# Ranking the pairs of PEER heads inside the query projection, with a shorter run of GpSimd low parts

### What is the reference?

```python
q = (x @ w_q).astype(F32).reshape(T, PEER_HEADS, PEER_DKEY)     # 8 heads, 2 x 128
s1 = jnp.einsum('thd,nd->thn', q[..., :PEER_HALF], keys1)       # 128 keys
s2 = jnp.einsum('thd,nd->thn', q[..., PEER_HALF:], keys2)
v1, i1 = lax.top_k(s1, 16)
v2, i2 = lax.top_k(s2, 16)
cand = (v1[..., :, None] + v2[..., None, :]).reshape(T, 8, 256)
cidx = (i1[..., :, None] * 128 + i2[..., None, :]).reshape(T, 8, 256)
sc, pos = lax.top_k(cand, 16)
idx = jnp.take_along_axis(cidx, pos, axis=-1)
gate = jax.nn.softmax(sc, axis=-1)
...
act = gelu(jnp.einsum('tkd,td->tk', u_tab[idx], x)) * gate
out = jnp.einsum('tk,tkd->td', act, v_tab[idx])
```

### Which lines change?

Three parts, all for the prompt tokens (`main`); the ranking of the sample tokens (`samp`) keeps its course.

1. The sums of pairs and the best 16 pairs of a head are taken inside the query projection, as soon as the head's two halves are ranked, for its two columns of tokens side by side.
2. The row offset of a pair's position was a product of 128x4096 f16 elements and a sum over it. It is now put together by fourteen operations of 128x256 elements, with some of the operands in PSUM.
3. GpSimd makes the low parts of 16 blocks of U (UA), not 20; the ungated trips of "ub" are 4, not 3 (G0), so the gating still begins at block 32. ScalarE's exponential moves from trip 4 to trip 2 of "ua".

```diff
+RECT_AT = [b for b in itertools.accumulate(c for _, r, c in RECTS for _ in range(r))]
-UA = 20
+UA = 16
-        G0 = 3
+        G0 = 4
...
+            def sums_of_head(h):
+                candidates(v, cnt, main, slice(h, 2 * PH, PH), 2)
+                cnt.wait()
+
+            def pairs_of_head(h):
+                r = main
+                hs_ = [(r.cand[:, j * PH + h, :], r.rest2[j], r.sc[:, j * PH + h], r.posu[:, j * PH + h])
+                       for j in range(2)]
+                for c, _, sc, _ in hs_:
+                    cnt.add(vv.max(sc[:, 0:8], c))
+                cnt.wait()
+                for c, _, sc, pos in hs_:
+                    cnt.add(vv.max_index(pos[:, 0:8], sc[:, 0:8], c))
+                for c, rest, sc, _ in hs_:
+                    cnt.add(vv.match_replace(rest, sc[:, 0:8], c, LOWEST))
+                cnt.wait()
+                for _, rest, sc, _ in hs_:
+                    cnt.add(vv.max(sc[:, 8:16], rest))
+                cnt.wait()
+                for _, rest, sc, pos in hs_:
+                    cnt.add(vv.max_index(pos[:, 8:16], sc[:, 8:16], rest))
+                cnt.wait()
             for b in range(2 * PH):
                 h, f = b // 2, b % 2
                 v.wait_ge(pss[L], b + 1)
                 best([(score[:, b, j * NK:(j + 1) * NK], main.val[:, f, j * PH + h], main.idu[:, f, j * PH + h],
                        main.rest[j]) for j in range(2)])
+                if f:
+                    sums_of_head(h)
+                    pairs_of_head(h)
             return best
+
+        def candidates(v, cnt, r, which, nh):
+            at = 0
+            for a0, na, nb in RECTS:
+                sh = [P, nh, na, nb]
+                cnt.add(nc.vector.tensor_tensor(
+                    r.cand[:, which, at:at + na * nb].rearrange("p h (a b) -> p h a b", a=na),
+                    r.val[:, 0, which, a0:a0 + na, None].to_broadcast(sh),
+                    r.val[:, 1, which, None, 0:nb].to_broadcast(sh), ALU.add))
+                at += na * nb

         def peer_keys_dve(v, cnt, r):
...
-            at = 0
-            for a0, na, nb in RECTS:
-                ...
+            if r is samp:
+                candidates(v, cnt, r, slice(0, nh), nh)

         def peer_pairs_dve(v, cnt, r, L):
-            for h in range(r.nh):
+            for h in range(r.nh if r is samp else 0):
...
+        def peer_row_offset_dve(v, cnt, r, pos, L):
+            vv = nc.vector
+            ts, stt = vv.tensor_scalar, vv.scalar_tensor_tensor
+            at, p_two, p_units, p_fives, p_threes = (ps[:, k // 2, r.n * (k % 2):r.n * (k % 2 + 1)] for k in range(5))
+            total, fives, threes = (r.picked[0].bitcast(F32)[:, k * r.n:(k + 1) * r.n] for k in range(3))
+
+            def past(out, a, offset):
+                return stt(out=out, in0=at, scalar=float(offset), in1=a, op0=ALU.is_ge, op1=ALU.add)
+
+            def plus(out, part, weight):
+                return stt(out=out, in0=part, scalar=float(weight), in1=total, op0=ALU.mult, op1=ALU.add)
+            v.wait_ge(pst, 2 * L + 2)
+            cnt.link(vv.tensor_copy(at, pos))
+            cnt.add(ts(total, at, float(RECT_AT[0]), float(RECTS[0][2]), ALU.is_ge, ALU.mult))
+            cnt.add(ts(p_two, at, float(RECT_AT[1]), float(RECTS[1][2]), ALU.is_ge, ALU.mult))
+            cnt.add(ts(threes, at, float(RECT_AT[4]), None, ALU.is_ge))
+            cnt.add(ts(fives, at, float(RECT_AT[2]), None, ALU.is_ge))
+            cnt.link(ts(p_units, at, float(RECT_AT[7]), 0.0, ALU.subtract, ALU.max))
+            cnt.add(plus(total, p_two, 1.0))
+            cnt.add(past(p_fives, fives, RECT_AT[3]))
+            cnt.link(past(threes, threes, RECT_AT[5]))
+            cnt.add(plus(total, p_units, 1.0))
+            cnt.link(past(threes, threes, RECT_AT[6]))
+            cnt.add(plus(total, p_fives, RECTS[2][2]))
+            cnt.link(past(p_threes, threes, RECT_AT[7]))
+            cnt.link(plus(r.row_start, p_threes, RECTS[3][2]))
+
-        def peer_first_dve(v, cnt, r):
+        def peer_first_dve(v, cnt, r, L):
...
+            if r is main:
+                peer_row_offset_dve(v, cnt, r, pos, L)
             L_(vv.tensor_copy(r.pos2, pos[:, :, None].to_broadcast([P, n, 2])))
             L_(vv.tensor_tensor(ranks2(r, ranks(r, r.past)), r.pos2[:, :, None, :].to_broadcast(pair),
                                 ranks2(r, starts[:, None, :].to_broadcast([P, n, TK])), ALU.is_ge))
+            if r is main:
+                L_(vv.tensor_tensor(heads(r, r.picked[1]), heads(r, r.past),
+                                    r.key_steps[:, :, None, :].to_broadcast(byhead), ALU.mult))
+                return
             cnt.add(vv.tensor_tensor(ranks(r, r.picked[0]), ranks(r, r.past), steps[:, None, :].to_broadcast([P, n, TK]),
                                      ALU.mult))
...
-                peer_u_act(act, L, "ua", 0, 4)
-                peer_u_act(act, L, "ua", 4, 5, exp_at=0)
+                peer_u_act(act, L, "ua", 0, 2)
+                peer_u_act(act, L, "ua", 2, 3, exp_at=0)
+                peer_u_act(act, L, "ua", 3, 4)
...
                 best = peer_topk_dve(v, cnt, L)
+                peer_pairs_dve(v, cnt, main, L)
                 peer_keys_dve(v, cnt, main)
-                peer_pairs_dve(v, cnt, main, L)
-                peer_first_dve(v, cnt, main)
+                peer_first_dve(v, cnt, main, L)
```

More of the change, by code:

```diff
@@ L1476, in peer_sample_dve @@
             elif part == 4:
-                peer_first_dve(v, cnt, samp)
+                peer_first_dve(v, cnt, samp, L)
             elif part == 5:
```

### What did one profiled run look like?

How to read it: one execution, slowest core, us unless ns; L and a number is a source line. 1 busy time by engine, 2 the same in 40 slices (tenths; PEclk the granted TensorE clock), 3 DMA queues, 4 the chain that set the end, 5 groups by cost and what they waited for, 6 DMA issues and landing times. The chain is left out here.

```text
span 2005.3 us, 48483 instructions
## 1 busy us (share of the span) xinstructions
PE 1853.6 (92%) x17692; PEld 1467.6 (73%) x17692; DVE 1648.8 (82%) x3225; ACT 1251.0 (62%) x2553; POOL 433.7 (22%) x375
## 2 busy tenths in 40 slices
PE   4469998999999999999999878989999999999998
PEld 4457677888888888888777756778888895444444
DVE  8975788788898888799777876887788987887997
ACT  8635786665655555665666657875666555666665
POOL 6311775000000122133100006760000001221330
PEclk9559999999999999999999689999999999999999
DMA  2105445555555888799755043455555567888995
GB/s 82 44 25 164 124 154 167 181 174 178 178 195 182 275 301 300 257 329 333 251 192 160 11 163 114 149 167 187 178 171 176 178 210 251 302 299 278 318 338 205
DMA packets 108056, 398.21 MB, mean 199 GB/s; under 512 B 12896, under 2 KB 13024, under 8 KB 107424
## 3 DMA queue, kind: packets, MB, share of 16 engines
q1 hardware_dynamic: 88992, 320.36, 47.7%
q0 software_dynamic: 18944, 76.33, 12.0%
HBM read 390.44 MB, written 6.19 MB: 198 GB/s over the span
## 5 line engine op out<-in xcount | busy, mean ns | idle before, releaser
L231 ACT ACTIVATE wsp<-ring 128x512 f16<-128x512 f32 x1200 | 750.6, 629 | 633.2 <-PE ps L294 477.9
L292 PE MATMUL ps<-hs,wsp 128*128 128x256 f16 (+1 forms) x2672 | 739.7, 277 | 27.9 <-POOL wsp L242 13.4
L294 PE MATMUL ps<-hs,wsp 128*128 128x256 f16 (+1 forms) x2672 | 739.4, 277 | 0.0
L293 PE MATMUL ps<-hs,wsp 128*128 128x256 f16 (+1 forms) x2672 | 739.4, 277 | 0.0
L244 DVE SCALAR_TENSOR_TENSOR wsp<-ring,wsp 128x512 f16<-128x512 f32 x624 | 417.8, 690 | 148.7 <-ACT wsp L231 147.3
L251 DVE SCALAR_TENSOR_TENSOR wsp<-ring,wsp 128x1024 f16<-128x1024 f32 x216 | 264.2, 1224 | 102.7 <-ACT wsp L231 98.3
L1796 PE MATMUL ps<-wsp,hT 128*128 128x512 f16 x1536 | 332.0, 379 | 0.0
L292 PEld LDWEIGHTS ps<-hs,wsp 128*128 128x128 f16 x2672 | 261.8, 98 | 74.0 <-POOL wsp L242 13.8
L294 PEld LDWEIGHTS ps<-hs,wsp 128*128 128x128 f16 x2672 | 261.9, 98 | 39.9
L293 PEld LDWEIGHTS ps<-hs,wsp 128*128 128x128 f16 x2672 | 262.0, 98 | 39.1
L1796 PEld LDWEIGHTS ps<-wsp,hT 128*128 128x128 f16 x1536 | 150.0, 98 | 180.8
(11 more groups left out here) (349 smaller groups left out, 2115.9 us busy)
## 6 DMA issues: line engine op xcount, KB each, us to landing
ring<-in_v SPq DMA_DIRECT2D x256, 512.0 KB, 5.2
ring<-in_ub SPq DMA_DIRECT2D x216, 512.0 KB, 3.5
ring<-in_ua SPq DMA_DIRECT2D x40, 512.0 KB, 3.5
ring<-in_wq SPq DMA_DIRECT2D x32, 512.0 KB, 3.5
ring<-in_win SPq DMA_DIRECT2D x32, 512.0 KB, 3.5
ring<-in_glu SPq DMA_DIRECT2D x16, 512.0 KB, 4.4
big<-in_hgs POOLq DMA_DIRECT2D x1, 4096.0 KB, 13.8
ring<-in_wout SPq DMA_DIRECT2D x8, 512.0 KB, 3.5
```

The lines of the kernel that those rows point to most:

```text
L231: nc.scalar.activation(wsp[:, k % 2, 0, cols], ring[:, k, cols], ACT.Copy, scale=scale).then_inc(hi_ready, 1)
L292: nc.tensor.matmul(out, w_hi, hi, start=start, stop=False, **kw)
L293: nc.tensor.matmul(out, w_hi, lo, start=False, stop=False, **kw)
L294: return nc.tensor.matmul(out, w_lo, hi, start=False, stop=stop, **kw)
```

### How long did it take before?

| | before |
|---|---|
| median of 3 runs | 2006.24 us (2005.62 to 2010.38) |
| profiled execution, its own time | 2007.0 us |
| its span in the trace | 2005.3 us |
| TensorE busy | 1853.6 us (92%) |
| VectorE busy | 1648.8 us (82%) |
| ScalarE busy | 1251.0 us (62%) |
| GpSimd busy | 433.7 us (22%) |

### What was predicted before the run?

VectorE's ranking and TensorE's supply of GpSimd blocks were taken to bind at once; both would end near 317 us, and adding four blocks back gave 328 instead of 330 us, 4 us over two layers: 2002 us, range 1995 to 2010.

### Faster or slower?

Run time went up by 0.82%.

| | before | after |
|---|---|---|
| median | 2007.17 us | 2022.95 us |
| ratio, with 95% interval | | 1.0082 (1.0069 to 1.0095) |
| span of the profiled execution | 2005.3 us | 2020.6 us |
| TensorE busy | 1853.6 us | 1858.2 us |
| VectorE busy | 1648.8 us | 1671.0 us |

The kernel became 0.8% slower, about 16 us, 8 us in each layer. The work of TensorE hardly grew; it waits more. The kernel before was run again beside the experiments, with a median of 2005.55 us; the ratios given there are to those runs, without one of 3098.88 us at a mean granted clock of 0.586.

A forecast was written before the change was run, and what follows sets the result against it.

The forecast's parts named there:

- the small sums: VectorE inside the query projection: forty small sums of pairs, estimated to cost 6 us a layer.
- The other terms of the sum: VectorE's end of ranking: 31 us taken out, 5 us added, 13 us spilled over, so 13 us earlier.
- The ranking of the pairs inside the projection: VectorE in the query projection: ranking two interleaved columns at a time, estimated at about 18 us.
- The slack of VectorE in the projection: VectorE idle 2.7 us in 10, about 13 us over 50 us, of which 11 can be used.
- spill: VectorE work moved into the query projection that does not fit its idle time there: 13 us.
- The row offset: VectorE behind the projection: product and reduction of 3.1 + 4.4 us replaced by fourteen 256-element operations, 5 us.
- the tail: VectorE's work behind the query projection, up to the ranking's end: 13 us earlier, near 317 us instead of 329.9.
- The other side: Pairs gain nothing from interleaving, sums are dear; tail ends near 324 us, TensorE waits: 2014 us; slower given 0.16.
- the bad case: VectorE's tiny sums in the projection cost 0.25 us each, part of the way to 2014 us.
- Late low parts: TensorE waits for GpSimd's low parts of U: 4 to 5 us remain a layer, from 6.7.
- TensorE's sixteen blocks: TensorE's covering blocks of U take 42 us from about 271 us, with late low parts ending about 317 us.
- a gain of 2 us: Per layer, with the four blocks added back: 328 instead of 330 us, 4 us in all.

### Why was the prediction wrong?

The forecast was 2002 us, a small gain; the kernel took 2022.95 us, 0.8% more than before.

**The main cause.** The change takes four of the twenty blocks of U, about 10.4 us of TensorE's work a layer at 2.6 us a block, from the stretch in which VectorE finishes its ranking. Counted from GpSimd's first low part of U, TensorE was through 11.9 us earlier, but the ranking ended only 4.3 us earlier. TensorE then waited 8.1 us in the first layer and 7.9 us in the second for the last instruction of the softmax; before, it had waited 0.5 us. With 20 blocks and the rest of the change kept, that wait was gone and the kernel took 2001.6 us (0.9983 of the kernel before, run beside it at 2005.55 us; 0.9973 to 0.9993). With 16 blocks and the old ranking it took 2028.54 us (ratio 1.0113). A layer adds up: 7.6 us more of this wait and about 2 us at the lower clock (below), less 1.3 us of waits for low parts, are about 8 us.

**The step that failed: the small sums.** The ranking of a head's pairs needs the sums first, so the change turns five sums of all heads into forty of 16 to 32 elements, made while GpSimd subtracts. The forecast gave them 6 us a layer, an estimate with no measured duration behind it. Their durations add up to 16.9 us in the first layer, and with overlaps taken off they occupied VectorE for 14.3 us. Five of them took 0.55 us where GpSimd was idle and 3.27 us where it was busy. Each can wait for about one of GpSimd's instructions of 1.16 us, however short it is itself: the longest took 1.195 us. With one operand of each sum read from PSUM their durations add up to 6.8 us, and they occupied VectorE for 5.8 us with the copies that this needs; the ranking ended 7.9 us earlier (also counted from GpSimd's first low part of U), the wait went, and the kernel took 2004.2 us (ratio 0.9992, 0.9983 to 1.0002). So this one term decides between a loss of 16 us and no measurable change. The Trainium skill, SBUF — State Buffer, section "Who interferes with whom", says that a VectorE instruction with two SBUF inputs contends with a GpSimd instruction that reads SBUF; the traces agree: 455 ns for 16 elements with both operands in SBUF, 163 ns with one in PSUM.

**The other terms of the sum.** The ranking of the pairs inside the projection, two columns side by side, took 2.07 us a head (262.01 to 264.08 us), 16.6 us for eight; 18 were forecast. The slack of VectorE in the projection was sized at 11 us; 16.6 + 14.3 us of work were added there, and the ranking of the last head ended 26.6 us behind GpSimd's first low part of U, where the last ranking of scores had ended 5.4 us behind it before. That is 21.2 us of spill, where 13 were forecast, and about 10 us of slack used. The row offset took 5.4 us, forecast 5, and freed 7.5. The forecast took 31 us out of the tail; a tail shorter by 31 - 5.4 - 21.2 = 4.4 us is what the trace shows (4.3). With 6 us of sums it would have been shorter by about 13 us, as forecast, an estimate from these figures; the run with the sums' operand in PSUM, where sums and copies take 5.8 us, had 12.2 us. So the other terms of this sum were about right. Behind the projection other instructions were stretched or relieved in the same way (the cast of the key numbers 1.34 us instead of 0.43, the subtraction for the gates 0.43 instead of 1.22); they nearly cancel.

**The other side.** The forecast named the right way in which it could fail: dear tiny sums, a late tail, TensorE waiting for it, 2014 us, though its range ended at 2010 us. Of the two conditions it named only the sums came true: the pairs did gain from interleaving. It took 0.25 us for a sum as the bad case; the first layer's mean was 16.9 / 40 = 0.42 us. It also left out what a wait does to the clock. When work came back after the 8 us wait, TensorE was granted 0.50, that is 1.2 GHz, and from about 330.8 us the full 2.4 GHz again. The matmuls before that start every 0.213 us, later every 0.109 us; some fifteen of them and the slower transposes (1.54 us, before 0.87) make about 2 us a layer, an estimate from those times.

**What held.** Late low parts were put at 4 to 5 us, from 6.7 us before, and measured 5.4 us. What lowered them is not settled: with twenty blocks the new ranking had 5.5 us, but the old ranking with sixteen blocks had 4.3 us, less than the new one. TensorE's sixteen blocks ended at 318 us, 317 were forecast. The run with PSUM operands came close to the forecast time, 2004.2 us against 2002, but even with the tail short enough the shorter run of GpSimd blocks showed no measurable gain over the kernel before, and the variant that kept 20 blocks was the only one that gained. Counted from GpSimd's first low part of U, the transposes that wait for the ranking started 11.5 us earlier in the PSUM run than before, about 1 us more than the four blocks, where the forecast had a gain of 2 us. In that PSUM run ScalarE's exponential and its two table loads, moved into the ninth block, leave GpSimd 3.5 us without work, and TensorE then waits up to 3.0 us and runs at clock 0.50 for a moment (302 to 304 us); whether that is why it is slower than the variant with 20 blocks was not tried, nor were PSUM operands together with 20 blocks.

### What carries over to other kernels?

Work that is moved into another engine's idle time is to be priced at what runs beside it there: take the duration of each instruction from a stretch in which the neighbour is busy, and count the instructions, since a wait is paid for each and not for each element. When a change both shortens a tail and removes the work that covers it, test the two apart: here the shorter tail alone gained 0.2%, and with the cover cut as well it lost 0.8%. Where a short two-operand instruction of VectorE must run beside GpSimd, one operand in PSUM freed it from the wait.

### What did the runs show of the hardware?

- A sum of 128x16 f32 elements with both operands in SBUF took VectorE from 159 to 1173 ns, depending on GpSimd, whose subtraction of 128x512 elements took about 1.16 us. With one operand in PSUM the same sum took 160 to 166 ns.
- The operations with an operand in PSUM ran at their own pace beside a busy GpSimd: 0.41 to 0.42 us for 256 elements between 300 and 302.5 us, where GpSimd worked without a break.
- Two independent rankings issued side by side take less than two in a row: 2.07 us for two columns of 54 sums, against 21.2 us / 16 = 1.32 us for each alone.
- In the kernel before with 16 blocks, whose last matmul ahead of the wait started at 313.6 us, TensorE's granted clock read 1.00 from 314 to 316 us, 0.74 in the next two and 0.50 (1.2 GHz) from 318 us on.
